# Weight units loaded whole, 1 MB into two slots of the ring, from the fifth unit on

## The diff under test

One load of 1 MB fills two neighbouring slots of `raw` and raises only the even slot's semaphore. It is issued when the two halves that held those slots have both been split (`lo_done` at n-2, n the unit's first half). ScalarE waits for the even slot's semaphore for both halves. The first four units keep loads by half. The `gate_load` that stood behind the second of four halves now stands behind the first of two units.

```diff
+            def whole(slot, n):
+
+                row = place(n) if isinstance(n, int) else sp.snap(n)
+                sp.wait_ge(lo_done, n - 2 if isinstance(n, int) else sp.snap(n - 2))
+                src = stream[row:row + 2] if isinstance(row, int) else stream[bass.ds(row, 2)]
+                sp.dma_start(raw[:, slot:slot + 2, :], src.rearrange("a p n -> p a n")).then_inc(raw_full[slot], 16)
...
-                weight(2 * u % RING, 2 * u + 8)
-                weight((2 * u + 1) % RING, 2 * u + 9)
+                whole(2 * u % RING, 2 * u + 8)
...
                 with sp.Fori(0, 2 * (last - first) // RING) as i:
-                    for j in range(RING):
-                        weight(j, i * RING + 2 * first + 8 + j)
+                    for j in range(0, RING, 2):
+                        whole(j, i * RING + 2 * first + 8 + j)
...
-                    for n in range(4):
-                        weight(n, 2 * at + 8 + n)
-                        if n == 1 and 1 < 8 * g + i + 1 < KT:
+                    for n in (0, 2):
+                        whole(n, 2 * at + 8 + n)
+                        if n == 0 and 1 < 8 * g + i + 1 < KT:
                             gate_load(8 * g + i + 1)
...
                 slot = (2 * j + half) % RING
-                act.wait_ge(raw_full[slot], at.loads(j, half) * 16)
+                load = at.loads(j, half)
+                act.wait_ge(raw_full[slot if isinstance(load, int) and load < 3 else slot // 2 * 2], load * 16)
```

## The computation

```python
# block 1
h = rms_norm(x, norm_gain)
proj = einsum('bsd,de->bse', h, w_in)             # 2048 -> 8192
...                                               # gated conv, attention of 8 heads
x = x + einsum('bse,ed->bsd', y, w_out)           # 2048 -> 2048
# block 2, shift, scale and gate from silu(c) @ w_ada (2048 -> 6 x 2048)
...                                               # window attention and pooling, over w_in_2 and w_out_2
h = modulate(rms_norm_2(x, norm_mlp), shift, scale)
x = x + gate * (square(relu(h @ w_up)) @ w_down)  # 2048 -> 8192 -> 2048
```

## Where the time went without the edit

| | |
|---|---|
| time, median of 3 runs | 1635.21 us (1630.41 to 1635.43) |
| profiled execution, time and span | 1625.25 us, 1623.3 us |
| TensorE matmul busy | 1582.8 us, 98% |
| VectorE busy | 1230.7 us, 76% |
| ScalarE busy | 770.6 us, 47% |
| mean granted TensorE clock | 0.996 of full speed |
| bytes moved, mean rate | 372.53 MB, 229 GB/s |

### One profiled run, no edit

How to read it: one execution, slowest core, us unless ns; L and a number is a source line. 1 busy time by engine, 2 the same in 40 slices (tenths; PEclk the granted TensorE clock), 3 DMA queues, 4 the chain that set the end, 5 groups by cost and what they waited for, 6 DMA issues and landing times.

```text
span 1623.3 us, 29605 instructions
## 1 busy us (share of the span) xinstructions
PE 1582.8 (98%) x10378; PEld 1389.0 (86%) x10378; DVE 1230.7 (76%) x1816; ACT 770.6 (47%) x1065; POOL 30.5 (2%) x49
## 2 busy tenths in 40 slices
PE   6999999999999999999999999999999999999997
PEld 4788888778889988899899998888888888888886
DVE  7888788898988774789776767766777667776686
ACT  5545444444445553455455554445433553345442
POOL 0000000000001000000000000000000000000000
PEclk9999999999999999999999999999999999999998
DMA  8878877789977768633366756666699668966563
GB/s 313 295 275 294 302 287 277 281 313 329 330 283 217 233 243 294 251 105 105 105 196 194 219 181 192 183 185 189 184 275 277 189 189 257 279 200 188 174 188 109
DMA packets 94690, 372.53 MB, mean 229 GB/s; under 512 B 10032, under 2 KB 10560, under 8 KB 84112
## 3 DMA queue, kind: packets, MB, share of 16 engines
q1 hardware_dynamic: 88800, 333.87, 62.8%
q10 hardware_dynamic: 4608, 33.56, 5.7%
q0 software_dynamic: 1200, 4.02, 0.7%
HBM read 369.30 MB, written 2.10 MB: 229 GB/s over the span
## 4 chain that ended last, share of the span: by engine, by line
issue 72%; PE 24%; DVE 2%; DMA 0%; ACT 0%; POOL 0%; SPq 0%; POOLq 0%; DVEq 0%; ACTq 0%
PE G L442 6%; PE G L444 6%; PE G L443 6%; PE M L760 1%; PE S L747 1%; PE ADA L484 1%; DVE lo L1304 1%; PE S L734 1%; DMA ident<-ident_dram 0%; PE ADA L774 0%; PE S L735 0%; DVE t L1365 0%; DVE resid L1304 0%; PE M L696 0%; DVE actA L1339 0%
## 5 line engine op out<-in xcount | busy, mean ns | idle before, releaser
L910 ACT ACTIVATE hi<-raw 128x1024 fp32r<-128x1024 f32 x496 | 526.1, 1061 | 471.5 <-PE G L466 258.9
L1304 DVE TENSOR_TENSOR lo<-raw,hi 128x1024 fp32r<-128x1024 f32 x496 | 607.3, 1224 | 143.6 <-ACT hi L910 110.8
L465 PE MATMUL G<-actA,hi 128*128 128x512 f32 x1760 | 627.1, 397 | 2.8 <-DVE W L1304 2.8
L466 PE MATMUL G<-actA,lo 128*128 128x256 f32 x1760 | 497.7, 283 | 0.0
L465 PEld LDWEIGHTS G<-actA,hi 128*128 128x128 f32 x1760 | 331.3, 188 | 89.3 <-issue 11.7
L465 PE MATMUL G<-actB,hi 128*128 128x512 f32 x1024 | 358.7, 396 | 0.0
L466 PEld LDWEIGHTS G<-actA,lo 128*128 128x128 f32 x1760 | 331.7, 188 | 0.1
L466 PE MATMUL G<-actB,lo 128*128 128x256 f32 x1024 | 286.4, 280 | 0.0
L465 PEld LDWEIGHTS G<-actB,hi 128*128 128x128 f32 x1024 | 192.1, 188 | 45.6
L466 PEld LDWEIGHTS G<-actB,lo 128*128 128x128 f32 x1024 | 193.2, 189 | 0.0
L442 PE MATMUL G<-actA,hi 128*128 128x256 f32 (+1 forms) x576 | 166.2, 289 | 0.7 <-DVE actA L1339 0.7
(11 more groups left out here) (224 smaller groups left out, 1488.0 us busy)
## 6 DMA issues: line engine op xcount, KB each, us to landing
raw<-stream_dram SPq DMA_DIRECT2D x496, 512.0 KB, 4.3
ada_raw<-w_ada_dram SPq DMA_DIRECT2D x64, 1024.0 KB, 6.1
ada_raw<-w_ada_dram ACTq DMA_DIRECT2D x32, 1024.0 KB, 6.2
resid<-xT_dram SPq DMA_DIRECT2D x4, 512.0 KB, 5.7
ctx_tok<-ctx_tok_dram SPq DMA_DIRECT2D x1, 2048.0 KB, 9.5
W<-ctxT_dram POOLq DMA_DIRECT2D x16, 128.0 KB, 4.2
out_dram<-resid SPq DMA_DIRECT2D x3, 512.0 KB, 2.7
ada_raw<-pool_w_dram POOLq DMA_DIRECT2D x1, 1024.0 KB, 6.5
```

Of the source, the lines that this page charges most:

```text
L465: pe.matmul(bank[:], hi[:, slot, cols], x[:, k, 0:2 * T], start=(k == 0), stop=False, skip_group_check=True)
L466: m = pe.matmul(bank[:, 0:T], lo[:, slot, cols], x[:, k, 0:T], start=False, stop=(k == KT - 1), skip_group_check=True)
L910: return act.activation(dst, src, ACT.Copy)
L1304: return dve.tensor_tensor(dst, a, b, op)
```

## Timing with the edit

The edit hardly moved the run time (+0.49%).

The changed kernel takes 1638.83 us (median of 9 runs, 1634.13 to 1645.3), the kernel before 1632.32 us (median of 9, 1629.4 to 1635.43). The ratio is 1.0049, 95% interval 1.0033 to 1.0064: slower by half a per cent, about 6.5 us at the medians, where no difference was the likeliest case and 0.19 stood on slower.

The account below looks back on a forecast made before the run. The prediction took TensorE to bound the kernel where the change acts. With 0 removed from the path and 0 to 3 us added, it forecast 1635 us, range 1627 to 1645.

Parts of the forecast that it names:

- no difference: Whole kernel: a time within 0.3% of the kernel before, chance 0.71; faster by over 0.3% had 0.10.
- slower: Whole kernel: a time more than 0.3% above the kernel before, chance 0.19.
- TensorE bounds the kernel and its pace doesn't depend on the transfer rate: Two 100 us stretches: TensorE always busy, 569 to 576 matmuls per stretch at both 187 and 234 GB/s.
- one lateness: Weight loads, 820 to 1400 us: whole lands 8.5 us after half n-7 ends, lateness about 0, at worst 3.7 us.
- 6.1 us to spare before TensorE starves: Splits of weight halves, 820 to 1400 us: slack of three halves at 2.83 us less a 2.4 us split.
- Lateness doesn't pile up: Ring of four halves: a pair of slots turns round in 9.6 us, under the 11.3 us of the ring.
- Joined landing also lengthens the turn by one copy: Turn of a pair of slots: one ScalarE copy, 1.06 us, counted within the 9.6 us.
- The strongest way to slower: Where gate weights share the queue: landings of 9 us or more, turn 12.5 us, some 16 turns 1.2 us over, 1654 us.
- 0 to 3 us added: Whole kernel's path: the change removes 0 and adds 0 to 3 us.

## Afterwards

### Why the prediction was wrong

The forecast was no change at 1635 us, range 1627 to 1645. The changed kernel takes 1638.83 us against 1632.32, ratio 1.0049 (1.0033 to 1.0064), so it is slower by more than the 0.3% set for "no change". That 1638.83 lies in the range says little for the forecast: the range is 18 us wide, and the effect 6.5. **The cause is that the first half of a unit can no longer be split before the second has landed.** Neither the late issue by itself nor the 1 MB size makes the loss: with both halves issued late but signalled apart the kernel took 1630.42 us against 1630.14 (ratio 0.9999), with the early issue kept and only the wait for both halves added it took 1638.21 (1.0057), and with two 512 KB loads on one signal 1641.14 (1.0071). Behind gate loads (the 1 MB loads of modulation weights on SyncE's queue) the late issue adds to it: there one trace each lost 6.5 us in the changed kernel, 1.5 us with the joined landing and early issue, 1.0 us with the late issue and signals apart.

Point by point:

- *TensorE bounds the kernel and its pace doesn't depend on the transfer rate.* Right. Where only weights are loaded the changed kernel runs 577 matmuls in 100 us against 576.
- *The change delays the first half by one half-unit and joins its landing to the second's.* Right as a description. The forecast added both into one lateness and didn't ask what each costs.
- *The copies have 6.1 us to spare before TensorE starves (3 x 2.83 - 2.4).* Wrong, too large. This counted only TensorE's need for `lo`. VectorE works in order, and the accumulation that frees a PSUM bank stands behind the subtraction of the late half. In the changed kernel's trace of one stall TensorE went on at 1251.91 us, 3.8 us after the landing at 1248.1: copy 1.06, subtraction 1.22, accumulation 0.88, and the handovers. TensorE needs that bank at the same moment as the first half's `lo`, so the landing may come 3 x 2.83 - 3.8 = 4.7 us late. The stall bears this out: the slots were free at about 1242.4, a unit before the 1248.1 or so at which TensorE ended the next first half; the landing was 5.7 us late and TensorE stood for 1.0. The Trainium skill, TensorE: Matmul & The Clock Gate, on engine queue depths in Part 1, calls the queues of ScalarE and VectorE strict FIFO; the trace agrees, with an accumulation that came 5.7 us after its unit was done, behind the subtraction of the late half.
- *Lateness doesn't pile up, as a pair of slots turns round in 6.1 + 2.4 + 1.06 = 9.6 us, under the 11.3 in which TensorE uses up the ring.* **This is the step that failed.** 6.1 us was the median landing of 1 MB of modulation weights over the whole kernel (weight loads of 1 MB took 5.0), and behind a gate load it doesn't hold. A weight load of 1 MB issued 3.2 us behind a gate load landed in 9.7 us, so that its turn is at least 9.7 + 3.5 = 13.2 us (3.5 for two copies, one subtraction and the handovers), and 14.6 us where the accumulation stands between the two subtractions (issues at 1238.4 and 1253.0). Measured between issues to the same pair of slots, from 1190.5 to 1253.0 us: 13.5, 11.0, 13.5, 9.8 and 14.6 us, 12.5 us in the mean, over landings of 8.5, 6.3, 8.6, 4.9 and 9.7 us. So lateness does pile up (ScalarE's longest wait for a load in the kernel is 6.9 us, 3.5 before), and TensorE stalls once the 4.7 us are spent. The Trainium skill, DMA: Bandwidth & Descriptors, section Queues, rings and completion order, has each DMA engine consume a ring's descriptors in order; the 9.7 us behind a gate load and 5.0 us ahead of one agree.
- *Joined landing also lengthens the turn by one copy.* This was counted (the 1.06), but only in the turn of 9.6 us that seemed to have room for it. With signals apart, the first half's copy and subtraction run while the second is on its way, and the turn is landing + 2.4 and not landing + 3.5. The runs show that this overlap is worth the whole loss: two kernels with the same late 512 KB loads, one with a signal for each half and one with a common signal, took 1630.42 and 1641.14 us.
- *The strongest way to slower: gate loads lengthen the turn to 12.5 us, 1654 us at 1.2 us for each of 16 turns.* The mechanism was right. The mean turn of 12.5 us agrees in part by luck: the turns went from 9.8 to 14.6 us, as not every weight load met a gate load. Its price was about three times too high: by the matmuls counted in the two gate stretches the trace lost 3.0 + 3.3 us of TensorE, as the slack is spent first (whether that is the whole reason wasn't tested). With gate loads of 64 KB in place of 1 MB the changed kernel was at ratio 1.0025 in place of 1.0049.
- *0 to 3 us added.* Too little: the medians are 6.5 us apart. The end of the first block is part of it, and the forecast didn't cost it at all. There modulation weights of 1 MB come on two queues beside the stream (323 GB/s from 300 to 475 us in the kernel before). In the changed kernel's trace a load landed so late that ScalarE stood 6.63 us, and the chain behind it (copy, subtraction, gated product, square) made TensorE wait 3.78 us for a sum at 475 us. TensorE waited 0.85 us for the same sum in the kernel before, and 1.30 us in the changed kernel with small gate loads, whose code is the same up to there. From the changed kernel, ScalarE and then TensorE, and last TensorE in the kernel before:

```profile
470.09 1.06 ACT L915 ACTIVATE hi<-raw 128x1024 fp32r<-128x1024 f32 x1 [6.63 <-DMA raw<-stream_dram]
...
474.91 0.42 ACT L1065 ACTIVATE sq<-mix 128x256 f32<-128x256 f32 x1 [2.25 <-DVE mix L1310]
```

```profile
475.38 1.01 PE L518 MATMUL S<-ones,sq 128*128 128x1 f32 x4 [3.78 <-ACT sq L1065]
```

```profile
469.16 0.61 PE L513 MATMUL S<-ones,sq 128*128 128x1 f32 x4 [0.85 <-ACT sq L1059]
```

Where the 3 to 4 us (ratio 1.0025) arise that are left with small gate loads wasn't isolated by a run. Between the 1801st and the 3201st matmul, the end of the first block, the traces of kernels with a joined landing took 1.5 to 7.3 us more than that of the kernel before, and with the signals apart none more; so the joined landing costs there too, by an amount that differs from one execution to the next. The two traces of before and after alone would have misled: they are 20 us apart, the medians 6.5.

### What to carry to other kernels

Before two loads are merged under one signal, ask what the consumer did with the first while the second was on its way. What cost time here wasn't the later arrival as such but the turn of the buffer: landing, plus all of the work on both parts one after the other, against the time in which the ring is used up; take the landing from the stretch where another stream shares the queue, not the median of the kernel. Slack against the bounding engine is the least over everything that stands behind the late operation in the in-order queues, and the release of an output buffer counts among it.

### What the runs showed of the hardware

- The landing of a 1 MB load goes with its position in the queue of SyncE: 5.0 us when issued just ahead of a 1 MB gate load, 9.7 us when issued 3.2 us behind one. With no other loads (1010 to 1160 us) 1 MB took 4.9 us in the changed kernel and 512 KB 3.6 us in the kernel before, medians.
- TensorE stood from 471.6 to 475.4 us in the changed kernel, and within this stall the granted clock fell to its lower level, 1.2 GHz (the row below), and stayed there until about 480.6 us: mean 0.81 from 475 to 490 us, against 1.00 with late issue and the halves signalled apart. Matmuls on 256 columns then took 0.41 us where they took 0.28 before the stall. So a stall can cost more than its length.

```profile
474.00:475.00 1.00, 0.00 (x0) 0.00 (x0) 0.93 (x3) 0.09 (x1) 0.00 (x0) 0.50 0.12 49
```

- Around 1540 us the clock fell too, about when 32 matmuls of one column ran (mean 0.86 from 1525 to 1550 us in the changed kernel). It fell near the same matmuls with the late issue alone (0.95), whose time is that of the kernel before, and not in the traces of the kernel before and of the one with small gate loads (1.00), which run the same 32 matmuls. So this drop isn't tied to the change.
